# A four-layer hybrid decoder trunk: norm statistics from pair sums, attention scores in 64-row matmuls, and a new planning rule

**Profiler page.** The page is one execution under the profiler, slowest core; times in us unless marked ns, Lnnn a source line. Parts: engine busy times, 40 slices in busy tenths (PEclk is TensorE's granted clock), DMA queues, the critical chain, the costliest instruction groups (busy, mean ns, idle before and its releaser), DMA issues.

```text
span 5195.2 us, 119423 instructions; the slowest of 8 cores (5183.6 to 5195.2 us)
## 1 busy us (share of the span) xinstructions
PE 5079.4 (98%) x44216; PEld 4213.7 (81%) x44216; DVE 2141.9 (41%) x4390; ACT 2497.1 (48%) x5114; POOL 670.8 (13%) x1237
## 2 busy tenths in 40 slices
PE   8999999999999999999999999999999999999998
PEld 6887887878878788788787878878888788887887
DVE  2444325453254422544225443254422644226442
ACT  3466335563355633556335563355633546336472
POOL 1111111111111111111111111111111111111110
PEclk9999999999999999999999999999999999999999
DMA  9787987878878788787997868878688776887867
GB/s 169 117 131 123 146 141 115 133 124 144 140 115 135 120 143 141 119 135 117 173 172 113 135 117 136 137 118 133 112 138 139 118 126 117 138 138 119 132 112 145
DMA packets 272081, 685.42 MB, mean 132 GB/s; under 512 B 111520, under 2 KB 119584, under 8 KB 271328
## 3 DMA queue, kind: packets, MB, share of 16 engines
q0 software_dynamic: 218512, 646.07, 77.3%
q1 hardware_dynamic: 52288, 30.52, 2.7%
q10 hardware_dynamic: 720, 1.21, 0.1%
HBM read 1312.50 MB, written 20.96 MB: 257 GB/s over the span
## 4 chain that ended last, share of the span: by engine, by line
PE 92%; DVE 3%; DMA 3%; issue 1%; ACT 1%; DVEq 0%; POOL 0%; ACTq 0%; POOLq 0%
PE pb L520 92%; DMA w<-win 1%; DVE gx L538 1%; DMA w<-wgu 1%; DVE dg L538 1%; DVE kz L535 1%; ACT Rt L529 0%; ACT L529 0%; DMA w<-wdn 0%; DMA x<-x 0%; DVE sg L544 0%; DVE gxs L535 0%; ACT sg L529 0%; DVE mixT L538 0%; ACT qT L529 0%
## 5 line engine op out<-in xcount | busy, mean ns | idle before, releaser
L520 PE MATMUL pb<-xnF,w 128*128 128x272 bf16 x22528 | 2648.6, 279 | 21.1 <-DVE mixT L538 8.6
L520 PEld LDWEIGHTS pb<-xnF,w 128*128 128x128 bf16 x22528 | 2199.7, 98 | 452.1 <-issue 33.0
L538 DVE TENSOR_TENSOR hT<-sg,pb 128x272 bf16<-128x272 f32 x1408 | 591.2, 436 | 1882.0 <-PE pb L520 1497.8
L520 PE MATMUL pb<-hT,w 128*128 128x272 bf16 x11264 | 1324.8, 279 | 1.2 <-DMA w<-wdn 0.9
L520 PEld LDWEIGHTS pb<-hT,w 128*128 128x128 bf16 x11264 | 1101.8, 98 | 204.5 <-issue 1.8
L529 ACT ACTIVATE sg<-pb 128x272 f32<-128x272 f32 x1472 | 558.4, 396 | 1234.4 <-PE pb L520 1089.6
L162 POOL DMA_DIRECT2D w<-wgu x704 | 372.2, 529 | 2946.3 <-PE pb L520 2911.7
L529 ACT ACT_TABLE_LOAD x409 | 524.7, 1283 | 141.3 <-PE pb L520 127.3
L529 ACT ACTIVATE sqF<-pb 128x272 bf16<-128x272 f32 x512 | 202.1, 395 | 685.5 <-PE pb L520 685.5
L520 PE MATMUL pb<-xnM,w 128*128 128x272 bf16 x2816 | 357.5, 290 | 62.2 <-ACT qT L529 47.2
L520 PEld LDWEIGHTS pb<-xnM,w 128*128 128x128 bf16 x2816 | 283.0, 101 | 130.2 <-issue 69.0
(11 more groups left out here) (103 smaller groups left out, 3127.6 us busy)
## 6 DMA issues: line engine op xcount, KB each, us to landing
w<-wgu POOLq DMA_DIRECT2D x704, 512.0 KB, 6.3
w<-wdn POOLq DMA_DIRECT2D x256, 704.0 KB, 9.1
w<-win POOLq DMA_DIRECT2D x96, 512.0 KB, 10.7
w<-wout POOLq DMA_DIRECT2D x64, 512.0 KB, 6.4
y<-x SPq DMA_DIRECT2D x32, 272.0 KB, 9.5
x<-x SPq DMA_DIRECT2D x28, 272.0 KB, 16.9
kso<-sk SPq DMA_DIRECT2D x4, 960.0 KB, 10.7
vso<-sv SPq DMA_DIRECT2D x4, 960.0 KB, 12.2
```

The costliest lines, as they stand in the source:

```text
L520: op("pe", lambda e: e.matmul(out, lhsT=lhsT, rhs=rhs, start=start, stop=stop, **kw), rd, wr, mark=mark, cost=max(0.026, 0.0035 + free_siz ...
L538: op("dve", lambda e: e.tensor_tensor(out=out, in0=a, in1=b, op=o), rd, wr, nowaw=nowaw, cost=dcost(out))
```

**Starting point.**

- time, median of 3 runs: 5198.14 us (lowest 5195.63)
- the profiled execution's own time: 5196.95 us
- its span, slowest core: 5195.2 us (all cores: 5183.6 to 5195.2)
- TensorE busy: 5079.4 us, 98%
- ScalarE busy: 2497.1 us, 48%
- VectorE busy: 2141.9 us, 41%
- GpSimd busy: 670.8 us, 13%
- granted TensorE clock: 0.994 of full speed
- DMA engines, weights queue: 77.3%
- chain that ended last: TensorE 92%, VectorE 3%, DMA 3%, issue 1%, ScalarE 1%

**Reference program.**

```python
for l in range(DEPTH):                      # 4 layers, D_MODEL 1024, D_FF 2816
  h = x + 0.5 * rms_norm(swiglu(rms_norm(x, g0), f1g, f1u, f1d), g1)
  u = rms_norm(h, g2)
  z = u @ w_in                              # q 512 | k 128 | v 128 | conv GLU 512 | pooling 256
  attn = window_attention(q, k_ext, v_ext, sinks, pos0)   # 8 heads of 64, 2 key heads, window 128
  conv = conv_module(g_ext, ...)            # depthwise, 31 taps, layer norm, SiLU, 256x256
  pool = pool_mixer(p_ext, ...)             # trailing means over 2, 4, 8, 16 positions
  h = h + rms_norm(concat([attn, conv, pool]) @ w_out, g3)
  x = h + 0.5 * rms_norm(swiglu(rms_norm(h, g4), f2g, f2u, f2d), g5)

def rms_norm(x, g):
    return x * rsqrt(mean(x * x, axis=-1) + 1e-6) * g
```

**Patch.** Three things are changed. In every RMS norm VectorE adds the squares of two neighbouring pieces, in place, and the ones-matmul runs on the four sums instead of the eight pieces (`pair`, `stats` and their callers). Keys are stored once, in 128 rows that hold both key heads; a score matmul reads the 64 rows of its head and the same 64 rows of `qT`, and the matmuls of the two heads stand one behind the other, into two banks. The planner has new constants, and the mixer's tasks another order: pooling projection first, mixer steps ranked ahead of the feed-forward whatever the pace, a step counted as ready when its input is at most 1.0 us away instead of 0.03; some small copies move between ScalarE and VectorE.

```diff
+AHEAD = {"act": 0.5, "dve": 0.8}
+NOW = 1.0
@@ Model.op
         for r in rd:
             st = max(st, r.wt)
+            if r.psum:
+                st = max(st, r.rt - 0.06)
@@ Sched.ready and Sched.run
-            t = max(t, self.M.eng[e] - 1.5)
+            t = max(t, self.M.eng[e] - AHEAD[e])
...
-                key = (0, 0.0, self.rank(k), n) if t <= now + 0.03 else (1, t, self.rank(k), n)
+                key = (0, 0.0, self.rank(k), n) if t <= now + NOW else (1, t, self.rank(k), n)
@@ buffers
-        kz = sb("kz", [P, 2, NB], BF16)
-        kzh = sb("kzh", [P, L, 2, 128], BF16)
+        kz = sb("kz", [P, NB], BF16)
+        kzh = sb("kzh", [P, L, 128], BF16)
@@ weight prefetch, in the cost model
-                    M.dma("pool", [], [r_w[slot]], 0.55, 3.75)
+                    M.dma("pool", [], [r_w[slot]], 0.6, 3.75)
@@ norms
+            def pair(src, regs, d):
+                tt(src[:, d, :], src[:, d, :], src[:, d + 1, :], ALU.add, regs[d:d + 2], [regs[d]])
+
             def stats(src, regs, half):
...
-                    for k in range(KC):
-                        mm(pb[:, 0:bn], onesm[:, :], src[:, k, b0:b0 + bn], k == 0, k == KC - 1,
-                           [regs[k], r_const], [pr], k == KC - 1)
+                    for k in range(0, KC, 2):
+                        mm(pb[:, 0:bn], onesm[:, :], src[:, k, b0:b0 + bn], k == 0, k == KC - 2,
+                           [regs[k], r_const], [pr], k == KC - 2)
@@ g_post (g_pre, g_down and the hooks that square x likewise)
-                yield (r_sq, 2, ())
+                yield (r_sq[KC - 2:], 0, ("dve",))
+                pair(sq, r_sq, KC - 2)
+                yield (r_sq[0:KC:2], 2, ())
@@ t_proj (the pooling projection's code stands first now, unchanged)
-                        for hi in range(2):
-                            cpy(kz[hi * 64:(hi + 1) * 64, hi, b0:b0 + bn], pk[hi * 64:(hi + 1) * 64, 0:bn], [prk], [r_kz], nowaw=True)
+                        cpy(kz[:, b0:b0 + bn], pk[:, 0:bn], [prk], [r_kz], nowaw=True)
                         if b == 1:
-                            act(stg[:, 0:32], pk[:, 240:272], AF.Copy, [prk], [r_stg[0]])
+                            cpy(stg[:, 0:32], pk[:, 240:272], [prk], [r_stg[0]])
...
-                                        ts(qzS[hi * 64:(hi + 1) * 64, hi * 4 + c, :], pb[hi * 64:(hi + 1) * 64, 240:272], 0.125, None,
-                                           ALU.mult, None, [pr], [r_qz], nowaw=True)
+                                        act(qzS[hi * 64:(hi + 1) * 64, hi * 4 + c, :], pb[hi * 64:(hi + 1) * 64, 240:272], AF.Copy,
+                                            [pr], [r_qz], nowaw=True, scale=0.125)
@@ att_scores
-                    for hi in range(2):
-                        for kb in kbs:
-                            pS, prS, iS = pa()
+                    for kb in kbs:
+                        bk = []
+                        for hi in range(2):
+                            bk.append(pa())
                             m0 = (hi * 2 + kb) * 512
-                            mm(pS[:, :], identb[:, :], maskp[:, m0:m0 + 512], True, False, [r_id, r_msp], [prS], False)
+                            mm(bk[hi][0][:, :], identb[:, :], maskp[:, m0:m0 + 512], True, False, [r_id, r_msp], [bk[hi][1]], False)
+                        for hi in range(2):
+                            h0 = hi * 64
                             if j == 0 and kb == 0:
-                                lhs, rk = kzh[:, l, hi, :], r_kzh
+                                lhs, rk = kzh[h0:h0 + 64, l, :], r_kzh
                             else:
                                 k0 = (j - 1 + kb) * P
-                                lhs, rk = kz[:, hi, k0:k0 + P], r_kz
-                            mm(pS[:, :], lhs, qT[:, :, j * P:(j + 1) * P], False, True, [rk, r_qT], [prS], True)
+                                lhs, rk = kz[h0:h0 + 64, k0:k0 + P], r_kz
+                            mm(bk[hi][0][:, :], lhs, qT[h0:h0 + 64, :, j * P:(j + 1) * P], False, True, [rk, r_qT], [bk[hi][1]], True)
+                        for hi in range(2):
+                            pS, prS, iS = bk[hi]
@@ norm_fin: one more point at which the planner may switch
+                    yield ([r_Rt], 0, ("dve",))
@@ the mixer's pace and the order of its tasks
-                    grp = Grp(lambda m: 78.0 * m / 40.0)
+                    grp = Grp(lambda m: 1000000.0 * m / 40.0)
...
+                    S.tasks[-7:] = [out, prj, glu, att, conv, ln, pool]
```

More of the change, by code:

```diff
@@ L37, in __init__ @@
         self.name = name
+        self.psum = False
         self.lw = None
@@ L94, in _waits @@
             add(r.lw)
-            if getattr(r, "psum", False):
+            if r.psum:
                 for s_, v_ in r.rd.items():
@@ L644, in g_pre @@
                         act(xn[:, d:d + 2, :], xs[s][:, d:d + 2, :], AF.Square, r_x[s][d:d + 2], squares[d:d + 2])
-                yield (squares, 2, ())
+                        if d:
+                            pair(xn, squares, d - 2)
+                yield (squares[KC - 2:], 0, ("dve",))
+                pair(sqsrc, squares, KC - 2)
+                yield (squares[0:KC:2], 2, ())
                 rs, rr = stats(sqsrc, squares, False)
@@ L699, in g_down @@
                     yield ([wpeek] + (r_h if d == 0 else []), 1, ())
+                    if d and d % 2 == 0:
+                        pair(sqF, r_sqF, d - 2)
                     w, rw, ws = wnext(wdn_d[l, wh, d], WSLOT, ("dn", l, wh, d))
@@ L809, in t_proj @@
                 def t_proj():
+                    yield ([wpeek] + C["xn"], 2, ())
+                    w5, rw5, ws5 = wnext(win_d[l, 5], 2048, ("in", l, 5))
+                    cpy(pu_g[:, :, 0:16], puh[:, l, :, :], [r_puh], [C["pu"]])
+                    for pc in range(2):
+                        if pc:
+                            yield ([], 2, ())
+                        for b in range(2):
+                            pb, pr, ip = proj(w5, rw5, pc * P, b)
+                            if b == 0:
+                                cpy(pu_g[:, pc, 16:288], pb[:, 0:272], [pr], [C["pu"]], nowaw=True)
+                            else:
+                                cpy(pu_g[:, pc, 288:528], pb[:, 0:240], [pr], [C["pu"]], nowaw=True)
+                                cpy(pus[:, pc, :, 16:24], pb[:, 240:272].rearrange("p (s t) -> p s t", s=4), [pr], [C[f"pus{pc}"]])
+                            pf(ip)
+                        if pc == 1:
+                            wdone(ws5)
+                    for pc in range(2):
+                        dma("sp", psn_d[l, g, :, pc], pus[:, pc, :, 16:24], [C[f"pus{pc}"]], [], d_pus)
+                    if lastp:
+                        dma("sp", pp_d[l], pu_g[:, :, 513:528], [C["pu"]], [], d_pp)
+                    else:
+                        cpy(puh[:, l, :, :], pu_g[:, :, 512:528], [C["pu"]], [r_puh])
                     for b in range(2):
@@ L815, in t_proj @@
                         pk, prk, ik = proj(w, rw, 0, b)
-                        for hi in range(2):
-                            cpy(kz[hi * 64:(hi + 1) * 64, hi, b0:b0 + bn], pk[hi * 64:(hi + 1) * 64, 0:bn], [prk], [r_kz], nowaw=True)
+                        cpy(kz[:, b0:b0 + bn], pk[:, 0:bn], [prk], [r_kz], nowaw=True)
                         if b == 1:
-                            act(stg[:, 0:32], pk[:, 240:272], AF.Copy, [prk], [r_stg[0]])
+                            cpy(stg[:, 0:32], pk[:, 240:272], [prk], [r_stg[0]])
                             dma("sp", ksn_d[l, g], stg[:, 0:32], [r_stg[0]], [], d_stg[0])
                             if lastp:
-                                act(stg[:, 128:256], pk[:, 112:240], AF.Copy, [prk], [r_stg[1]])
+                                cpy(stg[:, 128:256], pk[:, 112:240], [prk], [r_stg[1]])
                                 dma("sp", kp_d[l], stg[:, 128:256], [r_stg[1]], [], d_stg[1])
@@ L859, in t_proj @@
                             wdone(ws)
[L860 to L881, removed]
                     A_xnM.recarve()
@@ L908, in att_scores_s @@
                     for hi in range(2):
-                        mm(pS[:, 256 + hi * 128:384 + hi * 128], kz[:, hi, 416:544], qzS[:, hi * 4:hi * 4 + 4, :], False, hi == 1,
+                        mm(pS[:, 256 + hi * 128:384 + hi * 128], kz[:, 416:544], qzS[:, hi * 4:hi * 4 + 4, :], False, hi == 1,
                            [r_kz, r_qz], [prS], hi == 1, True)
@@ L984, in t_att @@
                         yield ([r_Rt], 0, ("act",))
-                        norm_fin(*prev)
+                        yield from norm_fin(*prev)
                         yield ([v[1] for v in PP.values()] + [r_V], 2, ())
@@ L988, in t_att @@
                         if j == 3 and not lastp:
-                            cpy(kzh[:, l, :, :], kz[:, :, 384:512], [r_kz], [r_kzh])
+                            cpy(kzh[:, l, :], kz[:, 384:512], [r_kz], [r_kzh])
                             cpy(Vxh[:, l, :], Vx[:, 3, :], [r_V], [r_Vh])
```

(11 more changed lines are left out.)

**Effect.** New time over old: 0.9715, so faster.

The changed kernel takes 5049.16 us (median of 4, lowest 5045.26) against 5196.89 us before: ratio 0.9715, 95% interval 0.9693 to 0.9737, 148 us less.

What follows compares the result with a forecast made beforehand. The prediction took TensorE to bound the kernel, its matmuls covering 5079.4 of 5195.2 us. It summed 5198 - 114 (TensorE work) - 25 (waits) + 15 (new planner) = about 5074 and predicted 5070 us, range 5015 to 5130.

Steps and rivals of the forecast that it cites:

- three terms of its sum: Norm matmuls on TensorE 90 us less, score matmuls 24 us less, TensorE's waits 10 us less net.
- Ones-matmuls, forecast 90 us: RMS norm statistics on TensorE: half of 1536 matmuls against the ones tile go, 0.1176 us each, 90 us less.
- 90 us leave: Norm statistics: the time of the halved matmuls, 90 us, comes off TensorE's work.
- 15 us for its greed: Planner takes mixer steps up to 1 us early over ready FFN panels and plans ScalarE more tightly: 15 us added.
- Scores, forecast 24 us: Attention scores: 64-row matmuls in two array halves overlap in pairs, 27 us if fully, counted as 24 us less.
- Waits, forecast 10 us net: TensorE's waits for qT copies and input-projection weights: 25 us less, against 15 us added for the new planner.
- The strongest way to the other side: Mixer steps depending on exponentials stall TensorE 0.3 us at some 25 steps in 16 mixers, 120 us: about 5190 us.
- its largest term: The halved matmuls of the norm statistics on TensorE, 90 us less.

**Why the prediction was right, and where its steps were off.**

The prediction was 5070 us, 5015 to 5130, faster by over 2% at 0.68. Measured: 5049.16 us for 5196.89 before, ratio 0.9715 (0.9693 to 0.9737). The direction and the range held; of the three terms of its sum one was right in size and two were not.

**The main cause.** Two gains of about the same size make up the 148 us, and the whole is near what three small pieces give. First, moving one 32-column copy in each mixer from ScalarE to VectorE gave 70 us by itself (5128.37 us, ratio 0.9879), with TensorE's matmuls in the same order: ScalarE had stood 9.4 us at that copy, with the copies behind it for which TensorE waited 47 us in all. Second, the halved ones-matmuls of the norms gave nothing by themselves (5204.0 us, ratio 0.9998) and nothing on top of that copy (5133.58 us), but 79 us more as soon as the planner's step rule was changed as well (5054.6 us, ratio 0.9723): how near a step's input must be, and how far ahead ScalarE and VectorE are planned. Which half of that rule does it wasn't measured. The rest of the change adds nothing that can be told apart from that.

**Ones-matmuls, forecast 90 us.** Right in columns: the three groups went from 195.8 to 106.2 us. But the step "90 us leave" took a drop of work for a drop of time. With the pair sums alone 89 us of matmuls went, TensorE's waits grew by 64 us (span less busy time, 115.8 to 179.8 us), 48 of them in a wait for the normalized pieces that had been 4.8 us, and 27 us more were lost to stretches at half clock (0.56 granted from 343.0 to 350.5 us, behind one of these waits). The planner had ended the mixer later, with seven blocks of the down projection (18 us) left to cover a chain of 22 us from the mixer's norm sum to the feed-forward, and in 8 of 16 mixers none behind the second norm sum of that chain. The adds weren't free either, as the prediction had it: VectorE runs five of them inside that chain, whose part up to the last square grew from 15.8 to 18.8 us. The prediction credited the planner with nothing here and even added 15 us for its greed; in fact the rule that was to cost is what makes the pair sums pay, with 36 us of work left over the same chain (28 us at the same place in the full change).

**Scores, forecast 24 us.** Mis-sized: about 1 us. The overlap is real, two 64-row matmuls start 3 to 4 ns apart and save 0.21 us. But the array goes from 128 rows to 64 and back around each pair, the next weights aren't loaded under the running matmul at such a change, and each change costs 0.1 us. Two matmuls that add the mask and two scores took 0.86 us before and 0.85 after. The prediction said that no row showed the overlap; the missing part was the price of entering and leaving it. With the masks of both key blocks first, and so both pairs behind one change of height, the eight matmuls took 1.50 us for 1.71. What the score part did gain when run alone (5176.76 us, ratio 0.9961) came mostly with its single key copy: 16 us less of waits for ScalarE's copies of the queries (qT).

**Waits, forecast 10 us net.** Mis-sized low: core 7 waited 49 us less, and got another 25 us from the clock. Of 60 us of waits for the query copies and the projections' weights 25 were to go; the 47 us of the query copies vanished whole, since they had one cause: ScalarE stood 9.4 us at a copy out of a bank that VectorE had to read first, with five query copies that could have run behind it. The prediction named the key copies and the new order, and not the copy at which ScalarE stood. It also left out that TensorE ran at half clock behind 12 of the 17 waits of over 2 us ahead of the input projections (granted clock 0.51 from 214.8 to 218.2 us): the projections took 357.5 us before and 332.4 after, for the same 2816 matmuls.

**The strongest way to the other side** was stalls at the mixers' steps that eat the gain, with 5190 us. It didn't come true for the whole, but it is no invention: the planning part alone, without pair sums and 64-row scores, held the moved copy, took the query waits away and put others in their place, such as 3.2 us ahead of the matmuls that multiply the softmax by the values, behind late ScalarE copies, and ended at ratio 1.0003. Why the full change fell on the good side is open; a fixed order computed from a model moves as a whole.

That the forecast came out near the time is luck in part: 23 us of overlap that weren't there stood against 64 us of waits and clock that it missed, and its largest term paid only because of a rule that it had entered as a cost.

**What to carry to other kernels.**

In the list of waits, follow the name to the engine that it blames, and look there for long idle time in front of a small instruction with ready work behind it (9.4 us before a copy of 0.2 us here); where two engines read one bank in turn, give the small read to the engine that reads the bank anyway. Less work on the bounding engine pays only if what covered the other engines' chains is still long enough, so compare the filler between a chain's start and its consumer, and behind its last link, in each version (31 us in the kernel before, 18 with the pair sums, 36 with the new rule, over a chain of 22; six blocks, none and six behind the second norm sum). Count the changes of height when matmuls of unlike height are to overlap: with one pair between two changes the gain was nothing, with two it was 0.21 us in 1.71.

**What the runs showed of the hardware beyond what was expected.**

- A change between 128-row and 64-row matmuls costs TensorE 0.1 us each way (starts 0.31 us and 0.32 us apart for 0.215), whichever bank is written. The Trainium skill states in "TensorE: Matmul & The Clock Gate", The mechanism, that weight loads overlap with running matmuls only where the row group differs (or, a few lines above, where they go to the background buffer). The trace agrees with the second: full-height weights load under a full-height matmul 0.21 us ahead of their own. The 64-row loads behind a full-height matmul, and the full-height ones behind 64-row ones, do wait; the page gives no price for that.
- Two 64-row matmuls of 512 columns on different halves take 0.23 us together where the next pair follows at the same height; one 128-row matmul took 0.22.
- Behind 12 of the 17 waits of over 2 us ahead of the input projections TensorE ran at 1.2 GHz for a stretch (0.51 granted from 214.8 to 218.2 us), and such a wait cost about half as much again; with the 47 us of waits gone the projections took 25 us less.
